# Experts 0 to 3 in two passes of one token tile each, tile 0 among the routing steps of tile 1

### Which function is being tuned?

```python
def hier_moe(h, w_group, b_group, w_router, b_router, w_gate, w_up, w_down):
    ...
    glog = (t @ w_group + b_group)
    g_idx = argmax(glog); p_g = softmax(glog)[rows, g_idx]
    elog = (t @ w_router + b_router).reshape(N, 4, 8)
    top_p, top_i = top_k(softmax(elog[rows, g_idx]), 2)
    weights = p_g[:, None] * top_p / sum(top_p)
    ...
    for e in range(32):                       # w_gate, w_up: 1024 x 256; w_down: 256 x 1024
        he = silu(t @ w_gate[e]) * (t @ w_up[e])
        out = out + combine[:, e:e + 1] * (he @ w_down[e])
```

### What does the change do?

Passes 0 and 1 no longer take two experts of both tiles. Pass 0 takes experts 0 to 3 of tile 0, pass 1 the same four experts of tile 1, in four 32-row strips of a bank. Their weights stand first in the load order. The routing steps of tile 0 move into the matmul sequence of the last two projection pieces; pass 0's gate and up products stand between the routing steps of tile 1, and its last two eighths of the up product stand behind pass 1's gate product. The `keep_clock` matmuls go. ScalarE evicts all gathered columns (VectorE took two of them before). Pair keys and weights are turned by eight matmuls from a broadcast column in place of four transposes. A place of experts 0 to 3 is reloaded when pass 1 has finished with it. Passes 2 to 15 stay as they were.

```diff
-WEIGHTS = []
-for _m in range(PASSES + 1):
+QUAD = range(P // TWIN)
+WEIGHTS = [("gate", _e) for _e in QUAD] + [("up", _e) for _e in QUAD]
+for _m in range(TT, PASSES + 1):
     if _m < PASSES:
         WEIGHTS += [("gate", 2 * _m), ("gate", 2 * _m + 1), ("up", 2 * _m), ("up", 2 * _m + 1)]
-    if _m >= 1:
-        WEIGHTS += [("down", 2 * _m - 2), ("down", 2 * _m - 1)]
+    WEIGHTS += [("down", _e) for _e in (QUAD if _m == TT else (2 * _m - 2, 2 * _m - 1))]
...
+        def quad_window(eng, t):
+
+            return [eng.value_load(offs_i[0:1, bass.ds(EXPERTS * WINDOWS * t + e, 1)], min_val=0, max_val=PAIRS) for e in QUAD]
+
+        def quad_tokens(dve, t, offs):
+
+            for e in QUAD:
+                dve.tensor_copy((xw, xw_second)[t][e // 2][:, :, TWIN * (e % 2):TWIN * (e % 2) + TWIN],
+                                xg[:, :, bass.ds(offs[e], TWIN)]).then_inc(FAST["xw_ready"], 1)
+
+        def quad_up(pe, t, part, ks):
+
+            if ks[0] == 0:
+                pe.wait_ge(FAST["xw_ready"], 4 * t + 4)
+                for e in QUAD:
+                    wait_chunk(pe, ("gate", "up")[part], e)
+            up = up_ps[t]
+            for k in ks:
+                for e in QUAD:
+                    ins = pe.matmul(up[TWIN * e:TWIN * e + TWIN, D_EXPERT * part:D_EXPERT * (part + 1)],
+                                    (xw, xw_second)[t][e // 2][:, k, TWIN * (e % 2):TWIN * (e % 2) + TWIN],
+                                    turned_in(chunk_of(("gate", "up")[part], e))[:, k, :], start=(k == 0), stop=(k == KD - 1))
+            if ks[-1] == KD - 1:
+                ins.then_inc(FAST[("gate_done", "up_done")[part]], 1)
+
+        def quad_down(pe, t):
+
+            pe.wait_ge(FAST["hturn_read"], t + 1)
+            if t:
+                pe.wait_ge(FAST["ysb_ready"], 2 * t)
+            for e in QUAD:
+                wait_chunk(pe, "down", e)
+            for half in range(2):
+                for f in range(FC):
+                    for e in QUAD:
+                        ins = pe.matmul(down_ps[half][TWIN * e:TWIN * e + TWIN, :], hidT[:, P * f + TWIN * e:P * f + TWIN * e + TWIN],
+                                        rows_in(chunk_of("down", e))[:, f, 512 * half:512 * half + 512], start=(f == 0), stop=(f == FC - 1))
+                ins.then_inc(FAST["down_done"], 1)
+
+        def quad_combine(pe, t):
+
+            pe.wait_ge(FAST["ysb_ready"], 2 * t + 2)
+            pe.wait_ge(FAST["sel_done"], t + 1)
+            for half in range(2):
+                ins = pe.matmul(acc_ps[t][half][:, :], selT[:, :], ysb[:, 512 * half:512 * half + 512], start=True, stop=False)
+            ins.then_inc(FAST["comb_done"], 1)
...
-                    m = e // 2
+                    m = max(e // 2, TT - 1)
...
+                def evict_gathered(t, ks):
+
+                    for k in ks:
+                        act.wait_ge(ga_done, (KD * t + k) // 2 + 1)
+                        act.activation(gathered(t, k), gather_ps(t, k), ACT.Copy, scale=g2[:, k:k + 1]).then_inc(xg_ready, 1)
...
+                        evict_gathered(0, range(KD // 2, KD))
...
+                    if t == 0:
+                        evict_gathered(0, range(0, KD // 2))
                 act.preload_act_table_set(SIGMOID_SET)
-
-                for k in (0, 1, 4, 5, 6, 7):
-                    act.wait_ge(ga_done, (KD + k) // 2 + 1)
-                    act.activation(gathered(1, k), gather_ps(k), ACT.Copy, scale=g2[:, k:k + 1]).then_inc(xg_ready_a, 1)
-
-                for m in range(PASSES):
+                evict_gathered(1, range(KD))
+                pass_sigmoid(act, FAST, 0, up_ps[0])
...
+                route(0)
                 add_x(2)
-                route(0)
+                columns(0)
+                offsets(0)
+                dve.tensor_copy(offs_i[:, 0:EXPERTS * WINDOWS], offs_f[:, 0:EXPERTS * WINDOWS]).then_inc(offs0_ready, 1)
+                dve.wait_ge(offs0_ready, 1)
+                starts = quad_window(dve, 0)
+
                 add_x(3)
                 for half in range(2):
                     dve.wait_ge(th_done, 2 + half + 1)
                     dve.tensor_copy(tT[:, 4 * half:4 * half + 4, P:2 * P],
                                     turned_x_ps[1][half][:, :].rearrange("p (k n) -> p k n", k=4)).then_inc(tT_ready, 1)
-                columns(0)
+                dve.wait_ge(pads_ready, 1)
+                dve.wait_ge(xg_ready, KD)
+                quad_tokens(dve, 0, starts)
                 dve.wait_ge(xh_step, 2)
                 route(1)
-                offsets(0)
                 columns(1)
                 offsets(1)
                 at = TT * WINDOWS * EXPERTS
                 link(dve.tensor_tensor(offs_f[:, at:at + 1], offs_f[:, at:at + 1], offs_f[:, at + 1:at + 2], ALU.max))
-                dve.tensor_copy(offs_i[:, :], offs_f[:, :]).then_inc(offs_ready, 1)
+                dve.tensor_copy(offs_i[:, EXPERTS * WINDOWS:], offs_f[:, EXPERTS * WINDOWS:]).then_inc(offs_ready, 1)
                 dve.wait_ge(offs_ready, 1)
-                first_offs = [window(dve, e, j) for e, j in experts_of(0)]
-                for k in (2, 3):
-                    dve.wait_ge(ga_done, (KD + k) // 2 + 1)
-                    dve.tensor_scalar(gathered(1, k), gather_ps(k), g2[:, k:k + 1], None, ALU.mult).then_inc(xg_ready_v, 1)
-                dve.wait_ge(xg_ready_a, KD + 6)
-                dve.wait_ge(xg_ready_v, 2)
-                dve.wait_ge(pads_ready, 1)
-                pass_tokens(dve, FAST, 0, experts_of(0), first_offs)
-
-                dve.wait_ge(rt_exp, 2 * TT)
-                for t in range(TT):
-                    R = rt_of(t)
-                    dve.tensor_scalar(pair_w[:, 2 * t:2 * t + 1], R["e2"], 1.0, R["gs"], ALU.add, ALU.mult).then_inc(v_step, 1)
-
-                    dve.tensor_scalar(pair_key[:, 2 * t:2 * t + 2], R["i"][:, 0:2], float(P), None, ALU.mult).then_inc(v_step, 1)
-                    steps += 2
-                dve.wait_ge(v_step, steps)
-                for t in range(TT):
-                    dve.reciprocal(pair_w[:, 2 * t:2 * t + 1], pair_w[:, 2 * t:2 * t + 1]).then_inc(v_step, 1)
-                    dve.tensor_tensor(pair_key[:, 2 * t:2 * t + 2], pair_key[:, 2 * t:2 * t + 2], rt_of(t)["rank"],
-                                      ALU.add).then_inc(v_step, 1)
-                    steps += 2
-                dve.wait_ge(v_step, steps)
-                for t in range(TT):
-                    dve.tensor_tensor(pair_w[:, 2 * t + 1:2 * t + 2], pair_w[:, 2 * t:2 * t + 1], rt_of(t)["e2"], ALU.mult).then_inc(v_step, 1)
-                    steps += 1
-                dve.wait_ge(v_step, steps)
-                for n, (pair, j) in enumerate(((pair_key, 0), (pair_key, 1), (pair_w, 0), (pair_w, 1))):
-                    dve.tensor_copy(spread[:, P * n:P * n + P].rearrange("p (t s) -> p t s", t=TT),
-                                    pair[:, j:2 * TT:2].unsqueeze(2).to_broadcast([P, TT, WIN])).then_inc(spread_ready, 1)
+                starts = quad_window(dve, 1)
+                dve.wait_ge(pads_ready, 2)
+                dve.wait_ge(xg_ready, 2 * KD)
+                quad_tokens(dve, 1, starts)
...
+                        if j == 2 and k == 1:
+                            turn_tokens(0)
+                        if j == 2 and k == 4:
                             logits(0)
+                        if j == 3 and k == 1:
+                            positions(0)
+                        if j == 3 and k == 4:
+                            gather(0, range(0, 4))
                         ins = pe.matmul(piece_ps[i % 2][:, :], yT[:, k, P * t:P * t + P], w[:, k, :], start=(k == 0), stop=(k == KD - 1))
                     ins.then_inc(piece_done, 1)
-                    if j == 2:
-                        turn_tokens(0)
-
-                def positions(t):
-
-                    pe.wait_ge(hot_ready, 3 * t + 2)
-                    pe.wait_ge(tT_ready, t + 1)
-                    pe.matmul(pos_ps[t][:, 0:EXPERTS], c("strict"), rt_of(t)["hot"], start=True, stop=True)
-                    pe.matmul(pos_ps[t][:, EXPERTS:3 * EXPERTS], ones, rt_of(t)["both"], start=True, stop=True).then_inc(pos_done, 1)
-
-                def gather(t):
-
-                    pe.wait_ge(xh_ready, t + 1)
-                    pe.wait_ge(sel_ready, t + 1)
-                    for k in range(KD):
-                        if t and k % 2 == 0:
-                            pe.wait_ge(xg_ready_a, k + 2)
-                        ins = pe.matmul(gather_ps(k), xhat[:, t, k:D:KD], sel_g[t], start=True, stop=True)
-                        if k % 2:
-                            ins.then_inc(ga_done, 1)
-
-                def keep_clock(n):
-
-                    for _ in range(n):
-                        pe.matmul(side_ps[:, :], ident, c("iota"), start=True, stop=True)
-
-                positions(0)
+
+                gather(0, range(4, 6))
                 turn_tokens(1)
-                keep_clock(1)
```

(171 more changed lines are left out.)

### Where does the old version spend its time?

The page is one execution under the profiler, slowest core; times in us unless marked ns, Lnnn a source line. Parts: engine busy times, 40 slices in busy tenths (PEclk is TensorE's granted clock), DMA queues, the critical chain, the costliest instruction groups (busy, mean ns, idle before and its releaser), DMA issues.

```text
span 584.9 us, 8308 instructions
## 1 busy us (share of the span) xinstructions
PE 565.7 (97%) x3290; PEld 376.4 (64%) x3290; DVE 138.0 (24%) x515; ACT 122.0 (21%) x311; POOL 38.1 (7%) x39
## 2 busy tenths in 40 slices
PE   4999999999999999999999999899999999999995
PEld 3885488678856888888887457555444455554441
DVE  2441202234431221000111135311222111112222
ACT  4101212335643222501000125011111111111111
POOL 0011700100110000000033000000000000000000
PEclk9999999999999999999999999899999999999999
DMA  9949444441244322344499915699999999999972
GB/s 276 291 141 381 144 143 145 144 145 53 92 145 143 119 78 94 143 143 145 150 394 406 418 75 211 247 420 421 420 420 420 421 419 422 420 421 421 420 321 75
DMA packets 41461, 150.70 MB, mean 258 GB/s; under 512 B 6300, under 2 KB 8780, under 8 KB 29004
## 3 DMA queue, kind: packets, MB, share of 16 engines
q1 hardware_dynamic: 40640, 149.25, 65.5%
q10 hardware_dynamic: 780, 0.89, 0.5%
HBM read 149.07 MB, written 1.05 MB: 257 GB/s over the span
## 4 chain that ended last, share of the span: by engine, by line
PE 96%; DVE 1%; DMA 1%; ACT 0%; issue 0%; DVEq 0%; ACTq 0%
PE piece L1501 29%; PE score L478 10%; PE sum_ps L478 10%; PE piece L1482 9%; PE piece L1524 7%; PE score L531 5%; PE piece L549 5%; PE piece L1559 5%; PE outT_ps L531 5%; PE score L1392 2%; PE sum_ps L1451 1%; PE turn_ps L1409 1%; DMA cst<-constants_dram 1%; PE piece L1578 1%; PE value_ps L1422 1%; PE value_ps L1423 1%
## 5 line engine op out<-in xcount | busy, mean ns | idle before, releaser
L1501 PE MATMUL piece<-mid,stream 128*128 128x256 f32 x768 | 170.5, 380 | 0.3 <-DVE st L973 0.3
L1501 PEld LDWEIGHTS piece<-mid,stream 128*128 128x128 f32 x768 | 144.4, 190 | 22.1 <-issue 3.1
L1482 PE MATMUL piece<-stream,mid 128*128 128x512 f32 x128 | 57.1, 595 | 0.0
L1524 PE MATMUL piece<-mid,stream 128*128 128x256 f32 x192 | 41.6, 379 | 0.0
L1482 PEld LDWEIGHTS piece<-stream,mid 128*128 128x128 f32 x128 | 23.7, 190 | 26.4 <-issue 26.3
L1524 PEld LDWEIGHTS piece<-mid,stream 128*128 128x128 f32 x192 | 36.5, 190 | 5.0
L478 PE MATMUL sum_ps<-early,work 128*64 128x256 f32 x176 | 32.3, 380 | 0.5 <-DVE work L467 0.5
L549 PE MATMUL piece<-work 64*128 64x512 f32 x60 | 29.7, 615 | 0.3 <-ACT work L540 0.3
L478 PE MATMUL score<-early,work 128*64 128x256 f32 x192 | 25.3, 380 | 0.0
L478 PEld LDWEIGHTS sum_ps<-early,work 128*64 128x64 f32 x176 | 19.6, 137 | 7.1 <-issue 0.8
L467 DVE COPY work<-stream 128x256 f32 x64 | 14.4, 289 | 39.6 <-issue 31.4
(11 more groups left out here) (265 smaller groups left out, 738.1 us busy)
## 6 DMA issues: line engine op xcount, KB each, us to landing
stream<-in_w_in_dram SPq DMA_DIRECT2D x15, 2048.0 KB, 7.8
early<-in_w_e_up_dram SPq DMA_DIRECT2D x13, 1024.0 KB, 21.2
early<-in_w_e_gate_dram SPq DMA_DIRECT2D x10, 1024.0 KB, 13.6
mid<-in_w_e_down_dram SPq DMA_DIRECT2D x8, 1024.0 KB, 24.5
expert<-in_w_e_gate_dram SPq DMA_DIRECT2D x7, 1024.0 KB, 21.0
early<-in_w_e_down_dram SPq DMA_DIRECT2D x7, 1024.0 KB, 24.6
mid<-in_w_e_up_dram SPq DMA_DIRECT2D x7, 1024.0 KB, 20.6
stream<-in_w_branch_dram SPq DMA_DIRECT2D x3, 2048.0 KB, 7.7
```

What stands on the lines that cost most here:

```text
L1482: ins = pe.matmul(ps[:, :], hT[:, k, P * n:P * n + P], w[:, k, :], start=(k == 0), stop=(k == KD - 1))
L1501: ins = pe.matmul(ps[:, SEQ * half:SEQ * half + SEQ], w[:, k, P * ch:P * ch + P], hT[:, k, :], start=(k == 0), stop=(k == KD - 1))
L1524: ins = pe.matmul(piece_ps[i % 2][:, SEQ * half:SEQ * half + SEQ], w[:, k, P * ch:P * ch + P], branchT[:, BRANCH_ORDER[j // 4], k, :], sta ...
```

### How fast was the old version?

| what | value |
| --- | --- |
| time, median of 3 | 587.33 us |
| profiled execution | 586.83 us, span 584.9 us |
| TensorE matmul busy | 565.7 us, 97% of the span |
| chain that ended last | TensorE 96% |
| granted TensorE clock, mean | 0.995 |
| HBM read | 149.07 MB, 257 GB/s over the span |

### What did the forecast say?

Loading was to become the bound at the end: 1.5 us earlier reloads plus 4.1 us to spare allow 5.6 us, less than TensorE's 7.4, so 587.3 - 5.6 = 581.7 us; predicted 581.8 us, range 579.8 to 585.2.

### Faster or slower?

The edit saved 0.56% of the run time.

The kernel took 583.99 us (median, 583.2 to 584.22) where it took 587.29 before: ratio 0.9944, 95% interval [0.9932, 0.9956], 3.3 us faster. The profiled execution took 583.2 us with a span of 581.1.

The account below looks back on a forecast made before the run.

Parts of the forecast that it names:

- the bound: End of the kernel: loading allows 5.6 us, less than TensorE's 7.4, so loading becomes the bound, giving 581.7 us.
- TensorE's lead: Expert passes 0 and 1: both through at about 375.6 us instead of 384.3; less extra key matmuls, 7.4 us gained.
- the added key matmuls: TensorE's work: the extra key matmuls take back some 1.3 us of the gain.
- The start of reloads: End of pass 1's gate product: reloads start at 371.1 us, where the first was issued at 372.63, 1.5 us earlier.
- The loads' room at the end: Last pass: its up weights land at about 557.2 us and are used from 561.3, 4.1 us to spare.
- the end of all loading: Near the kernel's end: DMA, moving 422 GB/s, is finished only at about 567.2 us.
- The forecast's strongest way to a slower kernel: Tile routing, eviction and copies become one serial chain; TensorE stalls, clock falls, pass 1's gates 8 us late: about 589.7 us.

### Why was the prediction right, and which term was mis-sized?

The forecast was 581.8 us, 5.5 us faster; the kernel took 583.99, 3.3 us faster. The direction was right, and so was the bound: the loads limit the end. The gain came out 2.2 us smaller than forecast, and nearly all of that is one term, the room that the loads had at the end.

**The main cause of the measured outcome.** The change gives TensorE a lead of 7.74 us (pass 2 of the experts starts at 381.30 us, before at 389.04), but the stream of weight loads (chunks of 1 MiB into places that earlier passes free; about 420 GB/s from 376 us to 562) starts only 1.38 us earlier (first reload at 371.25, before 372.63). What reaches the end is those 1.38 us and the 2.0 us that the loads had to spare: 3.4 us, measured 3.3. Most of the rest of TensorE's lead turned into waits for weights, 4.12 us in the last passes. Two runs show it from both sides. With the first reloads put off by some 4.3 us and TensorE's work unchanged, the kernel took 588.89 us, longer than before, although its pass 2 still began 6.9 us earlier than before the change. With the loads of three chunks cut to an eighth, the kernel after had none of these waits left and took 579.78 us, while the same cut in the kernel before changed nothing (587.01 us).

**TensorE's lead, 7.4 us forecast: right, 7.74.** The gate and up products of passes 0 and 1 were to end at 375.6 us and ended at 375.51. What went are the filler matmuls (2.6 us of them stood on the chain), the wait of 2.29 us ahead of the first pass, the first pass's products at a granted clock down to 0.50 (8.78 us where a pass at 1.00, 2.4 GHz, takes 7.06) and the gap of 1.1 us behind it. Before, the products of these passes ended at 384.29 us, 8.8 us later. The forecast took 1.3 us off that for the added key matmuls; these take 1.78 us (0.89 for each tile), but a wait of TensorE of 0.68 us ahead of the first down products went, and 1.0 us was lost. How much each part gave alone was not tried.

**The start of reloads, 1.5 us earlier forecast: right, 1.38.** The gate places of four experts come free only when the second tile has used them too, so the early work on tile 0 frees nothing.

**The loads' room at the end, 4.1 us forecast: the step that failed, about 2.0 measured.** The forecast put the end of all loading at 567.2 us, took four chunks at the full rate off it, and called that the landing of the last up chunk, 557.2 us, 4.1 us ahead of its use at 561.3. The trace of the kernel before has the landings themselves. The rows are the issues of that chunk and of the last of the four chunks behind it, then the same two with the time from issue to landing at the end of the row:

```profile
532.87 2.14 SPq L430 DMA_DIRECT2D early<-in_w_e_up_dram  x1
...
541.57 2.14 SPq L428 DMA_DIRECT2D expert<-in_w_e_down_dram  x1
```

```profile
early<-in_w_e_up_dram SPq DMA_DIRECT2D x1, 1024.0 KB, 26.3
...
expert<-in_w_e_down_dram SPq DMA_DIRECT2D x1, 1024.0 KB, 27.5
```

So the up chunk landed at 559.2 us, 2.1 us ahead of its use, and the last chunk at 569.1. The four chunks between them did take 9.9 us, 4 x 2.48 (1 MiB at 422 GB/s). What the forecast had wrong is the end that it counted from, 1.9 us too early.

It had read that end from the mean busy share of the 16 DMA engines, and the share does not give the last landing. The end in the kernel before (the last three columns are the granted clock, the DMA share and GB/s):

```profile
562.00:566.00 4.00, 4.00 (x34) 2.39 (x31) 0.70 (x2) 0.38 (x1) 0.00 (x0) 1.00 0.96 399
566.00:567.00 1.00, 1.00 (x6) 0.19 (x2) 0.81 (x3) 0.00 (x0) 0.00 (x0) 1.00 0.51 213
...
568.00:569.00 1.00, 1.00 (x16) 0.39 (x12) 0.00 (x0) 0.00 (x0) 0.00 (x0) 1.00 0.10 41
```

These shares, with 0.44 from 567 to 568 us, add up to an end at 566.9 us (the forecast said 567.2); the last data move at about 568.5, and the last chunk landed at 569.1. In the kernel after, the same count gives 562 + 4 x 0.79 + 0.29 = 565.5 us; the last data move at about 567.0, and the last chunk (issued at 540.10, 27.6 us to landing) landed at 567.7. So of the 2.2 us about 1.6 are the slow fall of the share, which fits engines that are not in step, and 0.6 or 0.7 lie between the last data and the landing. The Trainium skill's "DMA: Bandwidth & Descriptors", section "Why a DMA increments its semaphore by 16 and not by 1", states that the engines of one transfer finish independently and that only the full count means that all data landed; a share that falls off over more than 3 us fits that. Why the engines end apart was not tested. A run measures the room whatever the cause: with the reloads of the kernel before put off by 3.46 us it took 589.08 us, 1.7 longer, which leaves about 1.8 us of room (2.0 by the starts of the last up product in the two traces).

**The forecast's strongest way to a slower kernel** (stalls between the small steps, a lowered clock, the gates of the second pass 8 us late) did not come: the tile chains through VectorE and ScalarE still stand on the path, but TensorE waited 0.2 us ahead of each of the two passes and its clock stayed at 1.00.

### What carries over to other kernels?

Where two resources run nearly level, the gain of a faster front is not what the busy engine saves but the smaller of its lead and of the other's earlier start plus room; ask first which buffer the earlier work frees, and when. Read that room from the landing of the very transfer that is waited for, issue plus time to landing (532.87 + 26.3 us here, in the trace of the kernel before), not from the mean rate counted back from the end. A cut of the suspected resource in the kernel before and after (nothing measurable and 4.2 us here) shows in two runs on which side the bound has moved.

### What did the hardware show that was not expected?

The last up chunk needed 26.3 us from its issue to its landing in the kernel before and 26.43 us in the kernel after, and 26.34 and 26.39 us in the same two with their reloads put off: at 2.48 us a chunk (1 MiB at 422 GB/s) some 10.6 chunks were under way, an estimate that comes out nearly the same each time. The last chunk of all landed 2.2 us after the end that the mean DMA share gives, in both kernels (569.1 us against 566.9, 567.7 against 565.5); that lag, nearly one chunk's time, was not expected either.
